# Where eight late weight pieces are issued, and the order of the splits around them, in a hybrid HGRN2 and MoBA decoder step

## The chip, the cores and the metric

One core of one Trainium2 chip. The time is the device time of one execution in microseconds (us), the median of the runs of a kernel. The kernel before: 727.5 us, median of 3 runs (726.82 to 733.27).

## The reference, cut to what matters

One decoder layer for a prompt of 256 tokens and for 8 sequences of 4 new tokens with 2048 cached positions each. The normed and modulated input h is multiplied by a wide matrix w_in (1024 x 5632), whose columns are the HGRN2 inputs, the attention q, k, v, and two gates ua and ub of 1024 columns each. The sampled tokens attend to cached pages:

```python
proj = jnp.dot(h, w_in)
hq, hf, hi, hg, aq, ak, av, ua, ub = jnp.split(proj, splits, axis=-1)
...
kmean = jnp.mean(kb.astype(jnp.float32), axis=2)
gate = jnp.einsum('bhqd,bnhd->bhqn', qh, kmean)
_, sel = lax.top_k(gate, ksel)
...
merged = jax.nn.sigmoid(ua) * jnp.dot(o_a, w_proj_a) + jax.nn.sigmoid(ub) * jnp.dot(o_b, w_proj_b)
```

The gates ua and ub are not needed before `merged`. The scores of every cached page are needed before the top 3 blocks can be chosen, and only then can probabilities and values follow. Behind them come w_out, and a SwiGLU layer with w_gu and w_down.

## The kernel before, in words

Every engine runs a list written out by hand, and semaphores tie the lists together. All big inputs pass through a ring of four slots of 1 MB (`ring`, NSLOT = 4). RING (L267 to L280) is the order of what goes through it: 24 parts of w_ada, 14 of w_in ("in"), then 32 units of four cached key pages ("key", 0 to 31), among which 8 pieces of w_in stand ("piece", 0 to 7, one after keys 3, 6, 9 and so on to 24), then four late w_in parts and 32 units of value pages. Entry n uses slot n % 4, so that all pieces share slot 0 with key 0 and key 28, and keys 1 to 27 share the other three slots.

**SP** walks the ring in order and issues the loads. Ahead of entry n it waits in `slot_free` (L326) until the user of entry n - 4 is done: for a key, its transpose on VectorE (`key_slots`); for a piece, its second split (`lo_split`). The loop from L362 on has no branch for a piece: SP passes over it. One key unit is a register load (L309) and four page DMAs (L315).

**GpSimd (POOL)** loads the pieces itself. `load_piece(i + 1)` (L499 to L506) is called at the end of `lo_k(i)` (L492), so that it waits for its own subtraction alone; `load_piece(0)` stands ahead of the first `scale_level`. POOL's list around it (L508 to L538) has `queries` (the block queries Wk), `diff` and `scale_level` (the HGRN2 decay levels), and `lo_k`.

**A piece** is 512 KB: 1024 rows and 128 columns of w_in for gate ub. ScalarE (ACT) rounds it to fp32r in `hi_k(i)` (L593 to L598), which waits for the landing and for `w_used` 28 + i, that is for the matmuls of the piece before. POOL computes the remainder in `lo_k(i)` (L495). TensorE (PE) runs the 24 matmuls of `dense_k(i)` (L1542 to L1549) with both. There is one buffer for wk_hi and one for wk_lo. ACT copies the sum out in `evac_k(i)`.

**Keys.** VectorE (DVE) transposes unit u in 32x32 blocks (`turn_keys`, L1114 to L1123) from the ring to KT, which has two buffers; PE multiplies it with the block queries (`cached_keys(u)`, L1610 to L1625). After the fourth unit of a sequence ACT copies the raw scores (`raw_scores`, L687), PE permutes them (`restrip`, L1630) after the first unit of the next sequence, and ACT copies them again (`scores`, L692). A helper on DVE, `keep`, takes one HGRN2 gram result (`gram(gi)` on PE, L1676) after units 6, 8 and so on to 20; `block_sums` follows units 6, 10, 14 and so on.

**PE's order** is written out in `between` (L1779 to L1790): after unit u, `gram(gi)` at u = 5, 7, ... 19, `hgrn_states` at u = 23, and `dense_k(i)` at u = 5 + 3i, behind a gram that has the same u. `restrip` comes ahead of both.

**After the keys** everything (late w_in parts, choice of blocks, probabilities, values) follows from the last key unit: SP loads the three late w_in parts into the slots of keys 28 to 30, and ACT's `hi_late(18, 0)` waits until all 32 units have been used.

ACT's list for the stage is L699 to L744.

Of the kernel before, what the change touches and what calls it, by code (L numbers as in the profile page):

```python
# [24 lines left out]
P = 128  # L25
D = 1024
# [20 lines left out]
NSLOT = 4  # L47
BK = 4
BC = 512
# [66 lines left out]
def build(nc, inp, out):  # L116
# [124 lines left out]
    def sem(name):  # L241

        if name not in made:
            made[name] = nc.alloc_semaphore(name)
        return made[name]
# [35 lines left out]
    B0 = len(RING)  # L281
    N_OF = {r: n for n, r in enumerate(RING)}
    BW = B0 - 22
    assert all(N_OF["piece", i] % NSLOT == N_OF["piece", 0] % NSLOT and RING[N_OF["piece", 0] - NSLOT] == ("key", 0) for i in range(NPC))
    assert BW % NSLOT == 0


    def in_slot(n):

        pages = ("key", "value")  # L290
        kinds = pages if RING[n][0] in pages else ("ada", "in")
        return sum(RING[m][0] in kinds for m in range(n % NSLOT, n + 1, NSLOT))

    def w_src(name, row, col, rows=BK * P, width=BC):
# [3 lines left out]
    def piece(n):  # L298
        return ring[:, n % NSLOT, 0:DT * P].rearrange("p (k n) -> p k n", n=P)
# [19 lines left out]
    with block:  # L319

        @block.sync
        def _(sp):
# [39 lines left out]
            for n in range(NA, N_OF["value", 16]):  # L362
                kind, i = RING[n]
                if kind == "in":
                    load_in(n)
                elif kind == "key":
                    pages = page_numbers(SPE, 4 * i, 4)
                    slot_free(n)
                    load_pages(sp, "cache_k", pages, n % NSLOT)
                elif kind == "value":  # L370
                    pages = page_numbers(SPE, i, 4, NPG)
                    slot_free(n)
                    load_pages(sp, "cache_v", pages, n % NSLOT)
                if RING[n] == ("value", 1):

                    sp.wait_ge(sem("kt_used"), NKU)
                    for g in range(4):
                        sp.dma_start(S0[:, 2 * g:2 * g + 2], inp["state_hgrn"][0, 2 * g:2 * g + 2].rearrange("b h d e -> d b h e")).then_inc(sem("s0_landed"), 16)
# [51 lines left out]
        def _(pool):  # L430
# [61 lines left out]
            def lo_k(i):  # L492

                pool.wait_ge(sem("hi_split"), 4 * NF + i + 1)
                pool.tensor_tensor(wk_lo[:, :, :], piece(N_OF["piece", i]), wk_hi[:, :, :].bitcast(F32), ALU.subtract).then_inc(sem("lo_split"), 1)  # L495
                if i + 1 < NPC:
                    load_piece(i + 1)

            def load_piece(i):  # L499

                n = N_OF["piece", i]
                if i == 0:
                    pool.wait_ge(sem("key_slots"), 1)
                else:
                    pool.wait_ge(sem("lo_split"), 4 * NF + i)
                pool.dma_start(piece(n), w_src("w_in", 0, 9 * BC + P * i, rows=D, width=P)).then_inc(sem("piece_landed"), 16)  # L506

            queries(0)  # L508
            queries(1)
# [2 lines left out]
            diff(0)  # L512
            diff(1)
            pool.wait_ge(sem("kin_ready"), 1)
            load_piece(0)
            scale_level(0)
            queries(2)
            queries(3)
# [4 lines left out]
            lo_k(1)  # L523
            diff(2)
            scale_level(2)
            lo_k(2)
            diff(3)
            scale_level(3)
            diff(4)
            lo_k(3)  # L530
            scale_level(4)
            diff(5)
            scale_level(5)
            diff(6)
# [18 lines left out]
        def _(act):  # L553
# [39 lines left out]
            def hi_k(i):  # L593

                n = N_OF["piece", i]
                act.wait_ge(sem("piece_landed"), 16 * (i + 1))
                act.wait_ge(sem("w_used"), 4 * NF + i)
                act.activation(wk_hi[:, :, :], piece(n), ACT.Copy).then_inc(sem("hi_split"), 1)  # L598

# [105 lines left out]
            act.activation(hks[:, :, :], ps[0:TSA, 6, :].rearrange("p (h d) -> p h d", h=HH), ACT.Copy)  # L705
            act.activation(hvs[:, :, :], ps[0:TSA, 7, :].rearrange("p (h d) -> p h d", h=HH), ACT.Copy).then_inc(sem("h_tok"), 1)
            raw_scores(0)
            hi_k(0)
            scores(0)
            hi_k(1)  # L710
            evac_k(0)
            raw_scores(1)
# [4 lines left out]
            level_exp(3)  # L717
            raw_scores(2)
            scores(2)
            hi_k(3)  # L720
            evac_k(2)
            level_exp(4)
            level_exp(5)
            raw_scores(3)
            hi_k(4)
            evac_k(3)
            scores(3)
            level_exp(6)
            hi_k(5)
            evac_k(4)  # L730
# [2 lines left out]
            hi_k(6)  # L733
            evac_k(5)
            raw_scores(5)
            hi_k(7)
            evac_k(6)
            scores(5)
            act.wait_ge(sem("d_done"), 1)
            act.activation(D0[:, :, :], ps[:, 2, :].rearrange("p (h d) -> p h d", h=HH), ACT.Copy).then_inc(sem("d0_ready"), 1)  # L740
            evac_k(7)
            raw_scores(6)
            scores(6)
            raw_scores(7)  # L744

# [72 lines left out]
            def hi_b(w, rows=BK):  # L818

                n = w + BW  # L820
                s = n % NSLOT
                before = sum(kind in ("ada", "in") for kind, _ in RING[s::NSLOT]) + (2 if w >= 52 else 0)
                hi(w, "w_landed", s, 16 * (before + (n - (B0 if w < 52 else 52 + BW)) // NSLOT + 1), w % 2, rows)

            act.wait_ge(sem("oa_ready"), HH)
# [633 lines left out]
        def _(pe):  # L1459
# [320 lines left out]
            for gi in range(8):  # L1780
                between[5 + 2 * gi] = [lambda gi=gi: gram(gi)]
            for i in range(8):
                between.setdefault(5 + 3 * i, []).append(lambda i=i: dense_k(i))
            for u in range(NKU):
                cached_keys(u)
                if u % 4 == 0 and u:
# [167 lines left out]
```

## Time and profile before

| | us |
|---|---|
| median of 3 runs | 727.5 |
| the profiled execution's own time | 726.82 |
| its span, first to last instruction | 725.0 |
| PE busy | 639.3 |
| DVE busy | 396.2 |
| ACT busy | 273.6 |
| POOL busy | 101.5 |

All rows give microseconds from the start of the span, unless a duration is marked as ns. A view of the chain of waits follows the last instruction back to what released it, step by step. A timeline row is: start, duration, engine, line, operation, out<-in, count, and in square brackets the idle time ahead of it with what ended it. SPq is the queue of SP, which issues and waits. L numbers are lines of the kernel before.

### The profile page before, as it was taken

The numbers are of one execution on the slowest core, as the hardware profiler recorded it, in microseconds if no ns is written. First come the engines' busy times: TensorE is split into PE (matmuls) and PEld (weight loads), VectorE is DVE, ScalarE is ACT, GpSimd is POOL, SyncE is SP. The second block draws the span as 40 slices with busy tenths as digits, with TensorE's granted clock in tenths as the row PEclk, the third lists the DMA queues.
The fourth block names the chain that finished last, engine by engine and source line by source line (L and its number), as shares of the span: only waits on it lengthen the run. The fifth ranks groups of instructions, "written<-read, shape, count | busy, mean of one in ns | idle before, by whom it ended". The sixth has DMA issues, their size and how long they took to land.

```text
span 725.0 us, 13025 instructions
## 1 busy us (share of the span) xinstructions
PE 639.3 (88%) x5219; PEld 535.1 (74%) x5219; DVE 396.2 (55%) x490; ACT 273.6 (38%) x391; POOL 101.5 (14%) x94
## 2 busy tenths in 40 slices
PE   3649999996988876899998689977999999999996
PEld 1238898875876764874233189967999999999996
DVE  0741475556888756764874056767554544543522
ACT  1242536256222212464122133544654646432421
POOL 2050002405678420000000000003000000000001
PEclk9859999999999997999788679989999999999998
DMA  8995946689999979879999987421545455545201
GB/s 323 393 346 208 349 175 225 224 289 344 312 340 305 308 257 369 233 237 328 352 305 320 335 285 226 143 96 53 181 145 182 142 170 172 174 146 174 88 1 66
DMA packets 95347, 168.94 MB, mean 233 GB/s; under 512 B 6513, under 2 KB 37929, under 8 KB 92098
## 3 DMA queue, kind: packets, MB, share of 16 engines
q1 hardware_dynamic: 88274, 158.66, 64.0%
q0 software_dynamic: 1872, 6.51, 2.8%
q10 hardware_dynamic: 5152, 3.08, 1.5%
q8 instruction: 35, 0.57, 0.3%
q14 instruction: 14, 0.11, 0.0%
HBM read 163.51 MB, written 4.72 MB: 232 GB/s over the span
## 4 chain that ended last, share of the span: by engine, by line
PE 62%; DMA 12%; SPq 9%; DVE 7%; POOL 4%; issue 3%; ACT 3%; POOLq 0%; ACTq 0%; DVEq 0%
PE ps L1463 17%; PE ps L1465 16%; PE ps L1464 16%; SPq L315 6%; DMA ring<-w_in 6%; SPq L309 3%; DMA ring<-w_ada 2%; PE ps L1474 2%; DMA ring<-cache_k 2%; PE ps L1623 2%; POOL wk_lo L495 2%; DMA ring<-cache_v 2%; PE ps L1642 1%; PE ps L1847 1%; DVE KT L1123 1%
## 5 line engine op out<-in xcount | busy, mean ns | idle before, releaser
L956 DVE TENSOR_TENSOR w_lo<-ring,w_hi 128x1024 fp32r<-128x1024 f32 (+1 forms) x112 | 135.0, 1231 | 122.2 <-ACT w_hi L576 122.1
L1463 PE MATMUL ps<-h_hi,w_hi 128*128 128x288 f32 x576 | 172.8, 300 | 12.4 <-POOL h_lo L448 6.6
L1464 PE MATMUL ps<-h_lo,w_hi 128*128 128x288 f32 x576 | 170.6, 296 | 0.0
L1465 PE MATMUL ps<-h_hi,w_lo 128*128 128x288 f32 x576 | 170.1, 295 | 0.0
L576 ACT ACTIVATE w_hi<-ring 128x1024 fp32r<-128x1024 f32 (+1 forms) x112 | 113.7, 1040 | 142.8 <-PE ps L1465 84.7
L1463 PEld LDWEIGHTS ps<-h_hi,w_hi 128*128 128x128 f32 x576 | 108.7, 189 | 20.0 <-issue 16.1
L1465 PEld LDWEIGHTS ps<-h_hi,w_lo 128*128 128x128 f32 x576 | 109.2, 190 | 0.0
L1464 PEld LDWEIGHTS ps<-h_lo,w_hi 128*128 128x128 f32 x576 | 108.9, 189 | 0.1
L1123 DVE STREAM_TRANSPOSE KT<-ring 128x2048 f32<-128x2048 f32 x32 | 73.2, 2298 | 21.6 <-DMA ring<-cache_k 12.6
L1623 PE MATMUL ps<-KT,Wk 128*32 128x128 f32 x1024 | 36.4, 288 | 20.4 <-DVE KT L1123 20.4
L1463 PE MATMUL ps<-f_hi,w_hi 128*128 128x288 f32 x176 | 53.0, 301 | 0.0
L1464 PE MATMUL ps<-f_lo,w_hi 128*128 128x288 f32 x176 | 52.6, 299 | 0.0
L1465 PE MATMUL ps<-f_hi,w_lo 128*128 128x288 f32 x176 | 52.5, 298 | 0.0
L1642 PE MATMUL ps<-ring,Pt 128*32 128x512 f32 x256 | 41.1, 735 | 10.8 <-DMA ring<-cache_v 10.7
L1623 PEld LDWEIGHTS ps<-KT,Wk 128*32 128x32 f32 x1024 | 28.1, 115 | 30.0 <-DVE KT L1123 16.9
L1474 PE MATMUL ps<-ring,cs 128*32 128x512 f32 x192 | 27.6, 676 | 13.9 <-DMA ring<-w_ada 13.9
L1465 PEld LDWEIGHTS ps<-f_hi,w_lo 128*128 128x128 f32 x176 | 33.8, 192 | 0.0
L1464 PEld LDWEIGHTS ps<-f_lo,w_hi 128*128 128x128 f32 x176 | 33.8, 192 | 0.0
L1463 PEld LDWEIGHTS ps<-f_hi,w_hi 128*128 128x128 f32 x176 | 33.7, 191 | 0.0
L1402 DVE TENSOR_TENSOR fu<-ps,fa 128x576 f32<-128x576 f32 x11 | 8.3, 758 | 44.0 <-PE ps L1465 24.5
L550 POOL TENSOR_TENSOR x1c<-yc,x1c 32x512 f32<-32x512 f32 x2 | 2.5, 1254 | 213.9 <-ACT yc L939 213.9
L544 POOL TENSOR_TENSOR h<-xT,gain 128x256 f32<-128x256 f32 x1 | 0.6, 642 | 223.7 <-DVE xT L1375 223.7
(323 smaller groups left out, 1083.1 us busy)
## 6 DMA issues: line engine op xcount, KB each, us to landing
ring<-cache_k SPq DMA_DIRECT2D x128, 256.0 KB, 4.7
ring<-cache_v SPq DMA_DIRECT2D x128, 256.0 KB, 3.9
ring<-w_ada SPq DMA_DIRECT2D x24, 1024.0 KB, 7.5
ring<-w_gu SPq DMA_DIRECT2D x44, 512.0 KB, 4.6
ring<-w_in SPq DMA_DIRECT2D x18, 1024.0 KB, 7.1
ring<-w_down SPq DMA_DIRECT2D x10, 1024.0 KB, 5.0
ring<-w_in POOLq DMA_DIRECT2D x8, 512.0 KB, 6.4
ring<-w_out SPq DMA_DIRECT2D x4, 1024.0 KB, 7.0
```

The lines of the kernel that those rows point to most:

```text
L309: return nc.values_load_multi_w_load_instructions(at, engines=[engine], min_val=0, max_val=pools["cache_k"].shape[1] - 1, skip_runtime_bou ...
L315: queue.dma_start(ring[:, s, q * 512:(q + 1) * 512], pools[pool][0, bass.ds(pg, 1), :, :].rearrange("o p n -> p (o n)"))\
L495: pool.tensor_tensor(wk_lo[:, :, :], piece(N_OF["piece", i]), wk_hi[:, :, :].bitcast(F32), ALU.subtract).then_inc(sem("lo_split"), 1)
L576: act.activation(w_hi[:, par, k, :], slot4(s)[:, k, :], ACT.Copy).then_inc(sem("hi_split"), 1)
L956: dve.tensor_tensor(w_lo[:, par, k, :], slot4(s)[:, k, :], w_hi[:, par, k, :].bitcast(F32), ALU.subtract).then_inc(sem("lo_split"), 1)
L1123: dve.transpose(KT[:, u % 2, :, :], ring[:, s, :].rearrange("p (g n) -> p g n", n=512)).then_inc(sem("key_slots"), 1)
L1463: pe.matmul(dst, h, x_hi, start=first, stop=False)
L1464: pe.matmul(dst, h, x_lo, start=False, stop=False)
L1465: return pe.matmul(dst, l, x_hi, start=False, stop=last)
L1474: ins = pe.matmul(ps[32 * i:32 * i + 32, ADA_BANK[g], :], cs[:, k, :], ring[:, n % NSLOT, i * BC:(i + 1) * BC], start=k == 0, stop=k == DT ...
L1623: ins = pe.matmul(ps[32 * a:32 * a + 32, b % 2, j * P:(j + 1) * P], Wk[:, b, m // 2, 2 * a + m % 2, :], KT[:, u % 2, :, c * 32:(c + 1) * 3 ...
L1642: ins = pe.matmul(ps[32 * q:32 * q + 32, g, :], Pt[:, 4 * g + q, i, :], ring[:, n % NSLOT, q * 512:(q + 1) * 512], start=i == 0, stop=False)
```

## The change

The pieces are loaded by SP, in their place in the ring, instead of by POOL. They use the slot's own semaphore `w_landed`, so the count of earlier loads in a slot includes them. `load_piece` is gone from POOL's list. `lo_k(2)` and `lo_k(3)` move behind `diff(3)` and `scale_level(4)`. On ACT `hi_k(0)`, `hi_k(4)` and `hi_k(7)` stand behind `scores(0)`, `scores(3)` and `scores(5)`, `level_exp(4)` ahead of `hi_k(3)`, and `raw_scores(6)` ahead of `evac_k(7)`. On PE every `dense_k(i)` stands one key unit later, at u = 6 + 3i.

```diff
@@ in_slot
-        kinds = pages if RING[n][0] in pages else ("ada", "in")
+        kinds = pages if RING[n][0] in pages else ("ada", "in", "piece")
@@ SP, the loop over the ring
                 if kind == "in":
                     load_in(n)
+                elif kind == "piece":
+                    slot_free(n)
+                    sp.dma_start(piece(n), w_src("w_in", 0, 9 * BC + P * i, rows=D, width=P)).then_inc(sem(f"w_landed{n % NSLOT}"), 16)
                 elif kind == "key":
...
-                elif kind == "value":
+                else:
@@ POOL
                 pool.tensor_tensor(wk_lo[:, :, :], piece(N_OF["piece", i]), wk_hi[:, :, :].bitcast(F32), ALU.subtract).then_inc(sem("lo_split"), 1)
-                if i + 1 < NPC:
-                    load_piece(i + 1)
-
-            def load_piece(i):
-
-                n = N_OF["piece", i]
-                if i == 0:
-                    pool.wait_ge(sem("key_slots"), 1)
-                else:
-                    pool.wait_ge(sem("lo_split"), 4 * NF + i)
-                pool.dma_start(piece(n), w_src("w_in", 0, 9 * BC + P * i, rows=D, width=P)).then_inc(sem("piece_landed"), 16)
...
             pool.wait_ge(sem("kin_ready"), 1)
-            load_piece(0)
             scale_level(0)
...
             diff(2)
             scale_level(2)
+            diff(3)
             lo_k(2)
-            diff(3)
             scale_level(3)
             diff(4)
+            scale_level(4)
             lo_k(3)
-            scale_level(4)
             diff(5)
@@ ACT
-                act.wait_ge(sem("piece_landed"), 16 * (i + 1))
+                act.wait_ge(sem(f"w_landed{n % NSLOT}"), 16 * in_slot(n))
...
             raw_scores(0)
+            scores(0)
             hi_k(0)
-            scores(0)
             hi_k(1)
...
             scores(2)
+            level_exp(4)
             hi_k(3)
             evac_k(2)
-            level_exp(4)
             level_exp(5)
             raw_scores(3)
+            scores(3)
             hi_k(4)
             evac_k(3)
-            scores(3)
             level_exp(6)
...
             raw_scores(5)
+            scores(5)
             hi_k(7)
             evac_k(6)
-            scores(5)
             act.wait_ge(sem("d_done"), 1)
             act.activation(D0[:, :, :], ps[:, 2, :].rearrange("p (h d) -> p h d", h=HH), ACT.Copy).then_inc(sem("d0_ready"), 1)
+            raw_scores(6)
             evac_k(7)
-            raw_scores(6)
             scores(6)
...
-                before = sum(kind in ("ada", "in") for kind, _ in RING[s::NSLOT]) + (2 if w >= 52 else 0)
+                before = sum(kind in ("ada", "in", "piece") for kind, _ in RING[s::NSLOT]) + (2 if w >= 52 else 0)
@@ PE
-                between.setdefault(5 + 3 * i, []).append(lambda i=i: dense_k(i))
+                between.setdefault(6 + 3 * i, []).append(lambda i=i: dense_k(i))
```

An assertion on the ring's layout is dropped as well; it makes no instruction.

## Rows read from the trace of the kernel before

**Rows 1.** The page's 40 equal slices of the span (18.1 us each).

```profile
PEclk9859999999999997999788679989999999999998
DMA  8995946689999979879999987421545455545201
```

**Rows 2.** Chain of waits, 176 to 290 us: start, duration, what.

```profile
231.88 2.33 POOL wk_lo L495
...
234.49 6.11 DMA ring<-w_in
240.62 1.07 ACT wk_hi L598
...
262.29 2.36 POOL wk_lo L495
264.80 0.33 SPq L315
...
271.13 6.18 DMA ring<-cache_k
277.33 0.93 DVE KT L1123
```

**Rows 3.** SP's own waits, 160 to 290 us: total us, times, longest.

```profile
SPq L315 <- DVE KT L1123: 32.5, 19, 3.6
SPq L315 <- POOL wk_lo L495: 6.9, 1, 6.9
```

**Rows 4.** Sums by stretch: busy us (count) of PE, PEld, DVE, ACT, POOL; PEclk, DMA share, GB/s.

```profile
163.00:285.00 122.00, 98.32 (x1454) 81.94 (x1452) 90.60 (x58) 35.02 (x50) 63.43 (x52) 0.94 0.94 319
187.60:191.03 3.43, 3.43 (x30) 3.26 (x32) 3.32 (x3) 0.00 (x0) 0.08 (x1) 1.00 1.04 377
```

**Rows 5.** POOL's timeline, 130 to 290 us.

```profile
179.36 2.35 POOL L495 TENSOR_TENSOR wk_lo<-ring,wk_hi 128x1024 fp32r<-128x1024 f32 x1
182.01 0.93 POOL L506 DMA_DIRECT2D ring<-w_in  x1 [0.30 <-POOL wk_lo L495]
192.26 2.37 POOL L495 TENSOR_TENSOR wk_lo<-ring,wk_hi 128x1024 fp32r<-128x1024 f32 x1 [4.58 <-ACT wk_hi L598]
```

**Rows 6.** ACT's timeline, 150 to 300 us.

```profile
183.99 0.60 ACT L692 ACTIVATE S<-ps 128x512 f32<-128x512 f32 x1 [5.39 <-PE ps L1630]
```

**Rows 7.** DVE's timeline, 158 to 312 us.

```profile
177.56 2.31 DVE L1123 STREAM_TRANSPOSE KT<-ring 128x2048 f32<-128x2048 f32 x1 [1.70 <-DMA ring<-cache_k]
189.23 2.29 DVE L1123 STREAM_TRANSPOSE KT<-ring 128x2048 f32<-128x2048 f32 x1
194.94 1.33 DVE L1147 COPY_PREDICATED hA<-lvl,ps 128x1024 f32<-128x1024 uint8 x1 [0.44 <-PE ps L1676]
271.04 2.31 DVE L1123 STREAM_TRANSPOSE KT<-ring 128x2048 f32<-128x2048 f32 x1 [4.53 <-DMA ring<-cache_k]
274.64 2.31 DVE L1123 STREAM_TRANSPOSE KT<-ring 128x2048 f32<-128x2048 f32 x1 [1.29 <-DMA ring<-cache_k]
```

**Rows 8.** PE's timeline, 158 to 312 us.

```profile
180.02 1.93 PE L1623 MATMUL ps<-KT,Wk 128*32 128x128 f32 x32 [3.03 <-DVE KT L1123]
192.84 2.05 PE L1676 MATMUL ps<-hx 128*128 128x128 f32 x16
200.09 1.08 PE L1623 MATMUL ps<-KT,Wk 128*32 128x128 f32 x32
213.96 1.12 PE L1630 MATMUL ps<-raw,const 128*128 128x512 f32 x2
```

**Rows 9.** DMA issues over the whole span, KB each, median us to landing.

```profile
ring<-w_gu SPq DMA_DIRECT2D x44, 512.0 KB, 4.6
ring<-w_in POOLq DMA_DIRECT2D x8, 512.0 KB, 6.4
```

**Rows 10.** The line of SP's four state loads, 512 KB in rows of 512 bytes.

```profile
L378 SPq DMA_DIRECT2D S<-state_hgrn x4: 425/1176/3356, 292.6 to 297.3; - x4
```

**Rows 11.** PE's line of `hgrn_states`, grouped, 170 to 285 us.

```profile
L1687 PE MATMUL ps<-hvtok,hktok 128*128 128x128 f32 x16 | 3.5, 405 | 0.0
```

More of the change, by code:

```diff
@@ L283, in build @@
     BW = B0 - 22
-    assert all(N_OF["piece", i] % NSLOT == N_OF["piece", 0] % NSLOT and RING[N_OF["piece", 0] - NSLOT] == ("key", 0) for i in range(NPC))
     assert BW % NSLOT == 0
```

## The prediction

> **What bounds the kernel now.** I read the slices of the page first. The keys run from slice 9 to slice 15; TensorE's clock is at its full 2.4 GHz for most of them and the DMA engines are busy in nearly all [rows 1]. The sums by stretch say how full: from 163 to 285 us the DMA share is 0.94 at 319 GB/s, PE is busy 98 of 122 us and DVE 91 [rows 4]. No engine is at its limit throughout, so the waits between them decide, and the chain of waits names them. Its last third is a lap round one piece: POOL's subtraction ends, the next piece lands 6.11 us after its issue, ACT rounds it for 1.07, POOL subtracts for 2.36, and round again. The subtraction of piece 4 ends at 234.2 and that of piece 7 at 264.65: 30.4 us for three laps, 10.1 each [rows 2]. Then SP issues key 28, which uses the same slot. Its transpose starts at 271.04, that of key 29 at 274.64 and that of key 30 at 277.33, each released by its landing [rows 2, 7]. Everything later (late w_in parts, choice of blocks, values) hangs on the last keys. So the question of the case is: when does `lo_k(7)` end, which frees the slot of key 28? Now it is 264.65. What moves this moves the end of the kernel by as much, for behind it the chain goes through PE, ACT and DVE again with nothing beside it to absorb a shift.
>
> The wait on the pieces is cheap for SP now: SP waited once for `lo_k`, 6.9 us, ahead of key 28, and 19 times for a transpose, at most 3.6 us [rows 3]. SP runs past the pieces. The load of a piece waits on POOL, where only POOL's own list stands behind it.
>
> **The change, part by part.**
>
> *The load moves from POOL to SP.* Removed: eight issues of 0.93 us and about 0.3 of wait ahead of them on POOL [rows 5]. The new issue costs SP about what one of its others does, 0.33 us [rows 2]. The landing gets shorter: 512 KB came 6.4 us after a POOL issue (median), 4.6 after an SP issue for w_gu [rows 9]. A bare lap would be 0.1 + 4.6 + 1.07 + 2.36 + 0.1 = 8.2 instead of 10.1, and three laps 5.7 shorter. The Trainium skill (DMA: Bandwidth & Descriptors, Latency and other measured facts) has the first byte of a hardware-generated DMA at about 0.6 us and of a software one at about 1 us. By that figure, an estimate, three laps would gain 1.2 us. What hides the gain is the next part.
>
> *SP now waits in order.* This is the step that I think decides. Piece i + 1 may only be issued when `lo_k(i)` has ended (its slot), and keys 3i + 7 onward stand behind it in SP's list. Before, key 3i + 7 asked only for the transpose of key 3i + 4. These are the two times: for i = 0 that transpose ended at 179.87 [rows 7] and `lo_k(0)` at 181.71 [rows 5]; for i = 1, 191.5 and 194.63 [rows 5, 7]. Later `lo_k` trails by more, for keys kept flowing while piece 4 waited behind decay levels. So with the old times already each such key would go later. But the new order also makes a loop that did not exist: `lo_k(i)` frees keys 3i + 7 to 3i + 9; PE comes to `dense_k(i + 1)` only after key 3i + 9; `hi_k(i + 2)` waits for that; `lo_k(i + 2)` for `hi_k(i + 2)`. Two pieces make one round of this loop.
>
> *One round, from the end of lo_k(i) to the end of lo_k(i + 2).* Landing: keys 28 to 30 came to an idle DMA, the first page issued at 264.80, the third key's transpose starting at 277.33, 12.5 us for three keys [rows 2]. The 512 KB of the piece go ahead of them in the same queue; at the spacing of keys, 2.7 to 3.6 us per megabyte [rows 2, 7], that is 1.4 to 1.8, say 1.7. With 0.2 for SP: 14.4. Then transpose 2.3 [rows 7], scores of the unit 1.1 [rows 8], gram 2.0 where the unit is 9 or 15 [rows 8], dense_k 3.45 [rows 4], rounding 1.07 and subtraction 2.36 [rows 2], and 0.2 between engines: 24.9 without a gram, 26.9 with.
>
> *The start.* `hi_k(0)` now stands behind `scores(0)`, which starts at 183.99 and takes 0.60 [rows 6]. So it ends at about 185.6 and `lo_k(0)` at 188.0, 6.3 us after the 181.71 of before [rows 5]. POOL's queries, which now stand in front of nothing late, don't care. Before, this order had slack (it was not on the chain); now keys 7 to 9 stand behind it.
>
> *The rounds, summed.* `lo_k(0)` 188.0. `lo_k(2)`: a round with a gram, 26.9, and 0.9 because DVE's `keep(1)` (1.33 us [rows 7]) waits for the gram after late key 7 and stands ahead of key 9's transpose: 215.8. `lo_k(4)`: a round with a gram, `keep(4)` ahead of key 15 for 0.5, and `scores(3)`, now ahead of `hi_k(4)`: one more unit's scores 1.1, restrip 1.1 [rows 8], copy 0.6: 30.1, so 245.9. `lo_k(6)`: no gram at unit 21, but `keep(7)` ahead of its transpose, 1.1: 26.0, so 271.9. The last one is no full round. Key 24's slot comes free with key 21's transpose at 245.9 + 14.4 + 1.1 + 2.3 = 263.7. Four pages into a queue with work ahead take 6.2 (key 28's time from first page to transpose [rows 2, 7]): 269.9, transpose to 272.2. `hgrn_states` (3.5 us [rows 11]) holds PE until about 274.3, then the scores of unit 24 1.1, restrip 1.1, dense_k(6) 3.45: 280.0; rounding, subtraction and gaps 3.6: `lo_k(7)` 283.6. Against 264.65 that is **+19 us**. Key 28 then lands 6.2 after its issue as before and all behind it shifts by 19.
>
> *Clock.* After 3.03 us of idleness PE's next 32 matmuls took 1.93 us instead of 1.08 [rows 8]: the low level of 1.2 GHz. In each round PE has such a gap while keys land, in front of work on the loop. One instance costs 0.85 for the unit; all 6.5 us of PE work of a round at half speed would be 6.5 more. I take 1 us in all and keep 6 more for the range.
>
> *The other moves.* `diff(3)` ahead of `lo_k(2)` and `scale_level(4)` ahead of `lo_k(3)` feed the grams sooner; in my schedule POOL has time (63 of 122 us busy [rows 4]) and the grams wait for keys, so 0, with up to 1 us either way. `dense_k` one unit later is counted in the loop. `raw_scores(6)` ahead of `evac_k(7)` spares 0.4 at most. The counts of semaphores cost nothing.
>
> *Bounds.* From below: a piece after the median 4.6 [rows 9], then the keys at their fastest, 2.7 each [rows 2, 7], no wait for a keep, `hgrn_states` beside the landing. A round is then 23.4 or 25.4, plus 2.8 for `scores(3)`: 188.0, 213.4, 241.6, 265.0, and the last part gives `lo_k(7)` at 274.6, +10. Below that I see nothing but a landing that no row shows; a gain is excluded as long as SP really waits. From above: 19, and 6 of clock, and SP held in the issue: state loads with the same 512-byte rows took 0.43 to 3.36 us to issue [rows 10]. Seven pieces at 1.2 (the median) make 8: +33. I take +20, because the landing of three keys from a standstill is the nearest row and is exactly what happens here.
>
> **Sum.** The profiled execution took 726.8, 1.8 more than its span of 725.0. 726.8 + 20 = 746.8; the median of the runs is 0.7 above the profiled execution, so 747.
>
> **The rivals.** *Faster: the shorter landing wins.* Mechanism: in the tail the lap of a piece is the chain. If SP reaches piece i + 1 just as `lo_k(i)` ends and the keys behind it weren't needed yet, the laps into pieces 5 to 7 save 1.9 each, and the one into piece 4 as much if it comes onto the chain: 7.6, so 719. This is also what the Trainium skill would make one expect (DMA: Bandwidth & Descriptors, Issuing engine by pattern: a simple load goes to Sync, hardware generation is generally faster). It decides where `lo_k(i)` ends ahead of the transpose of key 3i + 4. For it: the tail is really bound by that lap [rows 2]. Against: `lo_k` trails the transpose already at i = 0 and 1, and `dense_k` now needs three keys from behind the gate. Chance 0.06. *Within 1%.* The loop closes, but a piece and three keys land in less than the 12.7 of my lower bound, say 10, which takes 3 off each of the rounds: +7 or less, 727 to 734. For it: SP needs only some 2 us for a key's four issues, so that SP is not the limit. Against: three keys alone, from idle, took 12.5 [rows 2]. Chance 0.08. *Much slower.* The clock stays low through the rounds, or SP is held at each piece's issue: the upper terms come in, 14 more, about 761. For it: rows 8 and 10. Against: after the one slow instance the next gram was at full speed again, 2.05 us [rows 8], and a piece comes alone, where the long issues came four in a row. Chance 0.13. *The forecast*, 735 to 756: chance 0.73.
>
> Within 1% (7.3 us) is about what a measurement of this kernel can't tell from no change. Slower by more: 0.73 + 0.13 = 0.86; same 0.08; faster 0.06. The range 733 to 760 leaves out the first rival, most of the second and about half of the third, some 2 in 10.
>
> **What would show it.** SP's waits: the one on `lo_k` becomes eight, with tens of us in all. `lo_k(0)` ends near 188, then the distances alternate, long (about 17 to 19) and short (8 to 12), and `lo_k(7)` ends at 280 to 286. The DMA share of the keys falls from 0.94 to some 0.82. Key 28's transpose starts near 290. From there to the end all is as before. A piece lands 4 to 5 us after its issue. Wrong it would be if `lo_k` ended ahead of SP at each piece, so that SP doesn't wait, or if the keys' landing after a gate were much below 12 us.

## The result and the profile after

The changed kernel takes 753.0 us (median of 4 runs, 750.96 to 754.58), against 727.16 for the kernel before beside it (4 runs). The ratio is 1.0336, with a 95% interval of 1.0273 to 1.0398. Every ratio in this document is taken from the fast runs of both kernels, measured beside each other, so it differs a little from the quotient of two medians (here 1.0355). The profiled execution took 751.95 us; its span is 750.1, where that of before was 725.0. So 25.1 us are to be found between the two traces.

The page's 40 slices of the changed kernel (18.75 us each) show where to look:

```profile
PEclk9859999998797977799978959999999999999998
DMA  8895946678758488977999998550464546445301
```

In slices 9 to 15 (counted from 0) the DMA row reads 8758488 where before it read 9999979 [rows 1], and the clock of TensorE shows sevens and eights where there were nines. I call the stretch from the transpose of key 1 to the transpose of key 28 the key stage. These are its sums, for the kernel before and then for the changed one (stretch and length, then busy us and count of PE, PEld, DVE, ACT and POOL, granted clock, DMA share, GB/s):

```profile
166.80:271.00 104.20, 87.25 (x1296) 73.45 (x1293) 79.38 (x51) 32.77 (x45) 62.47 (x51) 0.95 0.92 310
```

```profile
170.50:299.30 128.80, 92.01 (x1239) 76.38 (x1237) 79.85 (x52) 31.82 (x43) 55.93 (x44) 0.84 0.75 253
```

DVE and ACT do nearly the same work in both. POOL does 6.5 us less, as the seven issues of this stretch are gone. The stage is 24.6 us longer, the DMA engines stand still for more of it, and the clock is down from 0.95 to 0.84. The rest of the 25.1 is small: the stage begins 3.7 us later, keys 28 to 31 take 1.9 more, and 5.1 come back from the end of the last key's transpose to the end of the kernel.

Who waits? SP's own waits, 160 to 315 us, total, times and longest:

```profile
SPq L367 <- POOL wk_lo L497: 38.5, 6, 11.8
...
SPq L314 <- POOL wk_lo L497: 1.6, 1, 1.6
```

L367 is the issue of a piece. SP stood there for 38.5 us, for `lo_k` of the piece before; in the kernel before it had one such wait, 6.9 us, ahead of key 28 [rows 3]. The chain of waits (start, duration, what) shows one turn of the loop:

```profile
187.67 1.06 ACT wk_hi L588
188.79 2.36 POOL wk_lo L497
191.17 0.39 SPq L367
...
193.61 5.71 DMA ring<-cache_k
199.35 2.32 DVE KT L1113
201.72 1.94 PE ps L1613 x32
203.65 3.14 PE ps L1666 x16
...
216.77 1.07 ACT wk_hi L588
217.90 2.39 POOL wk_lo L497
220.31 0.39 SPq L367
...
222.75 6.17 DMA ring<-cache_k
228.94 2.32 DVE KT L1113
231.31 1.93 PE ps L1613 x32
233.25 3.68 PE ps L1666 x16
```

POOL's `lo_k` is followed at once by the issue of a piece, then by a key, its transpose, its scores, the gram, and in the end by the next `lo_k` of the same kind. Before, the chain went round one piece and no key stood in it from 231.88 to 264.80 [rows 2]. The eight `lo_k` on POOL's timeline give the dates that the prediction forecast (start, duration; in brackets the idle time ahead and its releaser):

```profile
188.79 2.35 POOL L497 TENSOR_TENSOR wk_lo<-ring,wk_hi 128x1024 fp32r<-128x1024 f32 x1 [5.71 <-ACT wk_hi L588]
196.85 2.34 POOL L497 TENSOR_TENSOR wk_lo<-ring,wk_hi 128x1024 fp32r<-128x1024 f32 x1 [1.01 <-ACT wk_hi L588]
217.90 2.38 POOL L497 TENSOR_TENSOR wk_lo<-ring,wk_hi 128x1024 fp32r<-128x1024 f32 x1 [2.18 <-ACT wk_hi L588]
228.61 2.35 POOL L497 TENSOR_TENSOR wk_lo<-ring,wk_hi 128x1024 fp32r<-128x1024 f32 x1
251.92 2.38 POOL L497 TENSOR_TENSOR wk_lo<-ring,wk_hi 128x1024 fp32r<-128x1024 f32 x1 [4.58 <-ACT wk_hi L588]
259.48 2.34 POOL L497 TENSOR_TENSOR wk_lo<-ring,wk_hi 128x1024 fp32r<-128x1024 f32 x1 [1.90 <-ACT wk_hi L588]
280.72 2.37 POOL L497 TENSOR_TENSOR wk_lo<-ring,wk_hi 128x1024 fp32r<-128x1024 f32 x1 [18.89 <-ACT wk_hi L588]
290.36 2.35 POOL L497 TENSOR_TENSOR wk_lo<-ring,wk_hi 128x1024 fp32r<-128x1024 f32 x1 [7.27 <-ACT wk_hi L588]
```

They end at 191.1, 199.2, 220.3, 231.0, 254.3, 261.8, 283.1 and 292.7: a short distance (7.5 to 10.7 us), then a long one (21.1, 23.3 and 21.3), and so on. In the kernel before the last one ended at 264.65.

Two things in this profile need a word before the experiments. The 3.7 us by which the stage begins later arise near 15 us, where both kernels are alike. TensorE's first 24 transposes, in the kernel before and in the changed one:

```profile
15.83 4.99 PE L1518 MATMUL ps<-const,xtok 128*128 128x128 f32 x24
```

```profile
14.93 6.95 PE L1508 MATMUL ps<-const,xtok 128*128 128x128 f32 x24
```

TensorE went over to its high clock earlier in one execution than in the other. I read that from the durations: in both traces eight matmuls of one kind take 1.93 or 1.94 us just ahead of these transposes and 1.06 behind them. In the 14 kernels profiled in this case the two things go together: the transposes take 4.99 to 5.05 us in the three that begin the stage at 166.6 to 166.9, and 6.95 in the eleven that begin it at 169.5 to 171.5. Three of those eleven time like the kernel before (`defer2`, `defer2_old` and `act_load` below). So I count this to the execution and not to the change, and compare stages by their lengths. And the 5.1 us at the end: 1.1 of them are between the keys and the values, 2.8 in the values, 1.2 behind them. The sums of the values, for the kernel before and the changed one:

```profile
311.50:414.70 103.20, 90.15 (x517) 38.98 (x520) 52.03 (x109) 29.98 (x67) 0.00 (x0) 0.83 0.93 315
```

```profile
340.60:441.00 100.40, 85.64 (x517) 37.59 (x519) 51.92 (x109) 29.96 (x67) 0.00 (x0) 0.88 0.95 321
```

The clock was 0.88 instead of 0.83 there, and PE was busy 4.5 us less with the same 517 matmuls. Nothing in the change touches this stage, and over the 14 profiles its length varies from 100.4 to 106.3 us with no pattern that I see (102.8 in `sp_load_only`, 105.0 in `sp_poolact` below). That is also a warning: one profile each can't tell two stages apart that differ by a few us.

### The profile page after: what moved, and what is told of

It is laid out like the page before. It is cut to its first block, busy times and chain, and to the rows that moved or that the text cites. A ratio compares the mean times of both kernels' runs of the same rounds, so it can differ in the third digit from the quotient of the medians.

```text
span 750.1 us, 13025 instructions
## 1 busy us (share of the span) xinstructions
PE 647.7 (86%) x5219; PEld 541.8 (72%) x5219; DVE 395.8 (53%) x490; ACT 273.7 (36%) x391; POOL 90.7 (12%) x86
## 4 chain that ended last, share of the span: by engine, by line
PE 64%; DVE 12%; DMA 11%; SPq 5%; ACT 3%; issue 3%; POOL 2%; POOLq 0%; ACTq 0%; DVEq 0%
PE ps L1453 16%; PE ps L1455 16%; PE ps L1454 16%; DMA ring<-cache_k 4%; SPq L314 4%; DMA ring<-w_in 4%; DVE KT L1113 4%; PE ps L1613 3%; DMA ring<-w_ada 2%; PE ps L1666 2%; PE ps L1464 2%; PE ps L1632 1%; PE ps L1837 1%; SPq L308 1%; POOL wk_lo L497 1%
## 5 line engine op out<-in xcount | busy, mean ns | idle before, releaser
L946 DVE TENSOR_TENSOR w_lo<-ring,w_hi 128x1024 fp32r<-128x1024 f32 (+1 forms) x112 | 134.1, 1224 | 122.3 <-ACT w_hi L566 122.2
L1113 DVE STREAM_TRANSPOSE KT<-ring 128x2048 f32<-128x2048 f32 x32 | 73.4, 2302 | 41.8 <-DMA ring<-cache_k 34.5
L1613 PE MATMUL ps<-KT,Wk 128*32 128x128 f32 x1024 | 42.1, 316 | 39.6 <-DVE KT L1113 39.5
L1613 PEld LDWEIGHTS ps<-KT,Wk 128*32 128x32 f32 x1024 | 31.4, 126 | 50.4 <-DVE KT L1113 40.9
L1632 PE MATMUL ps<-ring,Pt 128*32 128x512 f32 x256 | 38.8, 696 | 11.4 <-DMA ring<-cache_v 11.4
L1464 PE MATMUL ps<-ring,cs 128*32 128x512 f32 x192 | 29.9, 729 | 13.7 <-DMA ring<-w_ada 13.7
L1392 DVE TENSOR_TENSOR fu<-ps,fa 128x576 f32<-128x576 f32 x11 | 8.3, 757 | 44.1 <-PE ps L1455 24.6
```

Source lines behind the costliest of these rows:

```text
L946: dve.tensor_tensor(w_lo[:, par, k, :], slot4(s)[:, k, :], w_hi[:, par, k, :].bitcast(F32), ALU.subtract).then_inc(sem("lo_split"), 1)
L1113: dve.transpose(KT[:, u % 2, :, :], ring[:, s, :].rearrange("p (g n) -> p g n", n=512)).then_inc(sem("key_slots"), 1)
L1392: dve.tensor_tensor(fu[:, :, :], ps[:, base + 2:base + 4, 0:T], fa[:, :, :], ALU.mult).then_inc(sem("fu_ready"), 1)
L1464: ins = pe.matmul(ps[32 * i:32 * i + 32, ADA_BANK[g], :], cs[:, k, :], ring[:, n % NSLOT, i * BC:(i + 1) * BC], start=k == 0, stop=k == DT ...
L1613: ins = pe.matmul(ps[32 * a:32 * a + 32, b % 2, j * P:(j + 1) * P], Wk[:, b, m // 2, 2 * a + m % 2, :], KT[:, u % 2, :, c * 32:(c + 1) * 3 ...
L1632: ins = pe.matmul(ps[32 * q:32 * q + 32, g, :], Pt[:, 4 * g + q, i, :], ring[:, n % NSLOT, q * 512:(q + 1) * 512], start=i == 0, stop=False)
```

## The experiments

The theory at the start: SP's wait for `lo_k` gates the keys behind it, and with `dense_k` behind three gated keys this closes a loop of two pieces. The rivals: the new orders on PE, ACT and POOL cost it by themselves; or the low clock; or the loads, in rows of 512 bytes, slow the keys down merely by being in SP's queue. Each kernel was timed beside the kernel before on the same chip. The comparisons came in three groups, in which the kernel before had medians of 729.26 (19 runs), 729.43 (23) and 729.52 us (9); the expectations follow this order: the first group is `orders_only`, `sp_load_only`, `fill_idle` and `defer2`, the second `hi0_back`, `dense5`, `defer2_old` and `act_load`, the third the other four. This table has the results. The stage is read from one profile each, SP's waits are those for `lo_k`, ahead of pieces and of key 28 together.

| kernel | ratio to before (95%) | key stage, us | SP waits for lo_k, us |
|---|---|---|---|
| before | | 104.2 | 6.9 |
| after | 1.0336 (1.0273 to 1.0398) | 128.8 | 40.1 |
| orders_only | 1.0016 (0.9979 to 1.0053) | 105.6 | 6.7 |
| sp_load_only | 1.0144 (1.0088 to 1.0201) | 113.8 | 34.3 |
| defer1 | 1.0097 (1.0065 to 1.0129) | 112.8 | 32.3 |
| defer2 | 0.9999 (0.9962 to 1.0037) | 104.6 | 17.3 |
| fill_idle | 1.0289 (1.0201 to 1.0377) | 122.2 | 41.7 |
| sp_hi0 | 1.0200 (1.0129 to 1.0271) | 120.4 | 41.8 |
| sp_pe6 | 1.0153 (1.0082 to 1.0223) | 115.5 | 38.3 |
| sp_poolact | 1.0219 (1.0165 to 1.0273) | 120.0 | 42.4 |
| hi0_back | 1.0221 (1.0169 to 1.0273) | 119.9 | 41.9 |
| dense5 | 1.0306 (1.0264 to 1.0348) | 126.0 | 42.4 |
| defer2_old | 0.9966 (0.9936 to 0.9996) | 103.9 | 8.2 |
| act_load | 1.0027 (0.9996 to 1.0057) | 106.6 | 6.7 |

**The two halves apart.** `orders_only` has all the new orders on PE, ACT and POOL, and the pieces are still loaded by POOL. `sp_load_only` is the opposite: the loads on SP, with every order as it was.

```diff
@@ orders_only, against before: POOL's load_piece stays
-                between.setdefault(5 + 3 * i, []).append(lambda i=i: dense_k(i))
+                between.setdefault(6 + 3 * i, []).append(lambda i=i: dense_k(i))
             scale_level(2)
+            diff(3)
             lo_k(2)
-            diff(3)
...
@@ sp_load_only, against before: all orders stay
+                elif kind == "piece":
+                    slot_free(n)
+                    sp.dma_start(piece(n), w_src("w_in", 0, 9 * BC + P * i, rows=D, width=P)).then_inc(sem(f"w_landed{n % NSLOT}"), 16)
```

> The kernel before with all the new orders on PE, ACT and POOL, but the pieces still loaded by POOL. My theory (the loop closed by SP's in-order wait on the subtraction, through three keys): without SP's wait the keys flow, so the new orders cost only the later start of lo_k(0) (6 us) as far as it reaches key 28: 728 to 735 us. Rival 1 (the orders cost by themselves, the loader doesn't matter): 745 us or more. Rival 2 (loads in 512-byte rows on SP's queue slow the keys): 727 to 730.

> The kernel before with the pieces loaded by SP in ring order, and the old orders on PE, ACT and POOL. My theory: the loop is closed, but through two keys instead of three, and lo_k(0) ends 6 us earlier; a round from lo_k(i) to lo_k(i + 2) is about 22 to 24 us instead of 29, so lo_k(7) ends near 265 to 270: 727 to 736 us. Rival 1 (orders alone): 719 to 727, since the shorter landing is then a gain. Rival 2 (512-byte rows on SP's queue): 745 or more, DMA share of the keys no lower than before.

The orders alone cost nothing that can be measured (1.0016, stage +1.4 us). The load alone costs 1.44%, and 9.6 us in the stage; its median of 737.43 us lies just above the 727 to 736 that I had expected. SP's waits and the sums of the stage in `sp_load_only` have the same marks as the full change, only fainter:

```profile
SPq L367 <- POOL wk_lo L497: 30.7, 7, 10.6
...
SPq L314 <- POOL wk_lo L497: 3.6, 1, 3.6
```

```profile
166.90:280.70 113.80, 91.53 (x1291) 77.00 (x1293) 79.67 (x52) 32.15 (x44) 55.79 (x44) 0.91 0.83 284
```

The two halves don't add up: 0.2% and 1.4% alone, 3.4% together. The orders cost something only when SP gates the keys by them. SP's total wait is no measure of the price: with 34 to 42 us of it the stage is anything from 113.8 to 128.8 (table). What seems to count is what the keys behind the gate are needed for.

**Opening the gate.** If the wait in SP's list is the cause, it must help to issue each piece behind one or two of the keys that it held up, with everything else as in the changed kernel. The piece still waits for `lo_k`, in the same slot. Piece 0, which waits for no `lo_k`, stays where it is.

```diff
+            late = {}
...
                 elif kind == "piece":
-                    slot_free(n)
-                    sp.dma_start(piece(n), w_src("w_in", 0, 9 * BC + P * i, rows=D, width=P)).then_inc(sem(f"w_landed{n % NSLOT}"), 16)
+                    pass
...
+                if kind == "piece":
+                    late[n + (0 if i == 0 else 2)] = n
+                if n in late:
+                    m = late.pop(n)
+                    slot_free(m)
+                    sp.dma_start(piece(m), w_src("w_in", 0, 9 * BC + P * RING[m][1], rows=D, width=P)).then_inc(sem(f"w_landed{m % NSLOT}"), 16)
```

This is `defer2`; `defer1` has a 1 for the 2.

> The changed kernel, but SP issues each piece after piece 0 two keys later in its list (slots unchanged), so that keys 3i + 7 and 3i + 8 no longer stand behind lo_k(i). My theory: only key 3i + 9 stays gated; a round loses about 5 us of landing, with a piece that itself goes later, lo_k(7) ends 8 to 18 us earlier: 735 to 745 us. Rival 1 (orders) and rival 2 (512-byte rows) say no change: 751 to 755.

> The changed kernel with each piece issued one key later in SP's list. Between the changed kernel (1.0336, three keys behind the gate) and two keys later (0.9999): by the number of gated keys on the loop a round loses one landing (3 us), one transpose where it is exposed (2.3) and a clock drop: 8 to 14 us less than the changed kernel, 1.014 to 1.023. A rival in which the gate is all or nothing would put it within 2 us of one of the two.

The ratio falls from 1.0336 to 1.0097 and to 0.9999, the stage from 128.8 to 112.8 and to 104.6, which is that of before (104.2). Both did better than I had expected: I had thought that part of the loss would stay with two keys ahead. The whole loss of the change hangs on the place of seven issues in SP's list. The rival of the 512-byte rows falls too, for in `defer2` the same eight loads go through the same queue. SP's waits for `lo_k` in `defer2`, and the sums of its stage:

```profile
SPq L381 <- POOL wk_lo L503: 10.7, 4, 3.7
...
SPq L314 <- POOL wk_lo L503: 6.6, 1, 6.6
```

```profile
170.70:275.30 104.60, 88.54 (x1290) 75.03 (x1289) 79.63 (x51) 32.32 (x44) 55.88 (x44) 0.92 0.91 310
```

What an open gate looks like is seen best in the DMA engines' share of the same 140 us, 160 to 300, in 40 slices of 3.5 us. First the changed kernel, then `defer2_old` (below), whose transpose of key 28 starts at 274.1:

```profile
DMA  6699999007999958039979853006999957349999
```

```profile
DMA  5689999889999969989997799999991699999959
```

The zeros in the first row are the gates: 184.5 to 191.5, about 216 to 220, 247.5 to 254.5. Each ends with a `lo_k` (191.1, 220.3, 254.3). The fourth, ahead of 283.1, is the 3 and the 4. Behind each of the four, DVE stands for 6.3 to 7.2 us until the next key lands.

**The clock.** The changed kernel's clock is 0.84 in the stage, and units behind a gap take 1.94 us instead of 1.08. `fill_idle` adds matmuls into an unused part of PSUM, whose result nobody reads, in four of the gaps, sized to end about when the key comes. The wait for `kept` in the edit makes sure that DVE has read what an earlier gram left in the same bank of PSUM.

```diff
@@ PE, ahead of the wait for key unit u
+                if u in (7, 19):
+                    pe.wait_ge(sem("kept"), {7: 1, 19: 7}[u])
+                for _ in range({7: 50, 13: 36, 19: 48, 25: 24}.get(u, 0)):
+                    pe.matmul(ps[:, 6, 256:512], h_hi[:, 0, 0:P], h_hi[:, 0, 0:TP], start=True, stop=True)
```

> The changed kernel with matmuls of no use (50, 36, 48 and 24, into columns of bank 6 that nothing reads) ahead of key units 7, 13, 19 and 25, where PE idles behind the gate. Theory with a clock term: the units, grams and dense_k behind the four gaps run at full clock, units with a gram take 3.1 us instead of 4.5 to 5.6; 5 to 8 us less than the changed kernel, 745 to 748. Rival (the rounds are long by landing and DVE alone): the same as the changed kernel within 2 us, 751 to 755.

The stage goes from 128.8 to 122.2, 6.6 us less although PE has more to do, and its mean granted clock from 0.84 to 0.95. The ratio fell by less, to 1.0289, and the two intervals overlap, so the timed runs don't prove it; the traces show how it comes about. PE's timeline after the first gate, in the changed kernel and in `fill_idle`:

```profile
201.72 1.94 PE L1613 MATMUL ps<-KT,Wk 128*32 128x128 f32 x32 [6.10 <-DVE KT L1113]
203.58 3.21 PE L1666 MATMUL ps<-hx 128*128 128x128 f32 x16
206.72 1.08 PE L1613 MATMUL ps<-KT,Wk 128*32 128x128 f32 x32
```

```profile
194.75 5.91 PE L1612 MATMUL ps<-h_hi 128*128 128x256 f32 x48
200.99 1.08 PE L1617 MATMUL ps<-KT,Wk 128*32 128x128 f32 x32 [0.32 <-DVE KT L1113]
202.00 2.05 PE L1670 MATMUL ps<-hx 128*128 128x128 f32 x16
```

After 6.10 us of idleness the 32 matmuls of a key took 1.94 and the gram 3.21; behind the filler 1.08 and 2.05, the full clock. The 2 us go on into DVE, for `keep` waits for the gram, and key 9's transpose stands behind `keep`. DVE's timeline, the changed kernel and then `fill_idle`:

```profile
206.83 1.34 DVE L1137 COPY_PREDICATED hA<-lvl,ps 128x1024 f32<-128x1024 uint8 x1 [2.45 <-PE ps L1666]
208.06 4.48 DVE L1113 STREAM_TRANSPOSE KT<-ring 128x2048 f32<-128x2048 f32 x2
```

```profile
204.09 1.33 DVE L1137 COPY_PREDICATED hA<-lvl,ps 128x1024 f32<-128x1024 uint8 x1 [0.46 <-PE ps L1670]
205.31 2.30 DVE L1113 STREAM_TRANSPOSE KT<-ring 128x2048 f32<-128x2048 f32 x1
```

Key 9 had landed at 204.80 in the one and at 204.20 in the other, so it lay for 3.3 and 1.1 us. For keys 15 and 21 the trace gives 3.9 and 4.8, against 1.9 and 1.5. So the clock makes the gate dearer and is no cause beside it: with the clock at 0.95, as in the kernel before, the stage of `fill_idle` is still 18.0 us longer, and in `defer2`, where the gate is open, the clock is 0.92.

**Which of the orders.** Five kernels, each one step from a neighbour. `dense5` is the changed kernel with `dense_k` back at its old unit; `hi0_back` is the changed kernel with `hi_k(0)` back ahead of `scores(0)`; `sp_poolact` has both back. `sp_hi0` and `sp_pe6` go from the other side: they are `sp_load_only` with one of the two moved.

```diff
@@ dense5, and sp_pe6 the other way round
-                between.setdefault(6 + 3 * i, []).append(lambda i=i: dense_k(i))
+                between.setdefault(5 + 3 * i, []).append(lambda i=i: dense_k(i))
@@ hi0_back, and sp_hi0 the other way round
-            scores(0)
             hi_k(0)
+            scores(0)
```

> The changed kernel with PE's order undone alone: dense_k(i) at u = 5 + 3i. My theory: two keys instead of three stand in the loop, a round is about 3 us of landing and 3.4 us of transpose and scores shorter, three and a half rounds: 12 to 20 us less, 733 to 741, if scores(0) and scores(3) ahead of hi_k don't take it back. Rival (the place of dense_k doesn't matter, SP's wait alone does): 749 to 755.

> The changed kernel with one move undone: hi_k(0) stands ahead of scores(0) again. My theory: lo_k(0) ends 6 to 7 us earlier against the first keys, and the loop carries that to key 28: 744 to 749 us. Rival (the start is absorbed by a later wait, the rounds are set elsewhere): the same as the changed kernel, 751 to 755.

> Old orders and pieces on SP's queue (as sp_load_only, 1.0144 of before), and hi_k(0) behind scores(0) as in the change. My theory: the later start of lo_k(0) costs 6 to 9 us whenever keys stand behind lo_k: 743 to 748 us, ratio 1.023 to 1.027. Rival (it costs only together with the late dense_k): 1.014 to 1.017.

> As sp_load_only, with dense_k(i) at u = 6 + 3i alone added. If the third key in the loop is brought by PE's order: 5 to 10 us more than sp_load_only, ratio 1.021 to 1.028. If the orders on POOL and ACT (diff(3) ahead of lo_k(2), scores(3) and scores(5) ahead of hi_k) tie lo_k to the same key by another way, as dense5 suggests, then either alone suffices, and this one still costs most of it.

> The changed kernel with PE's order and hi_k(0) undone; so pieces on SP's queue and the other moves on POOL and ACT alone. If these moves close the loop through the third key by themselves: 5 to 8 us more than sp_load_only, near hi0_back (1.0221). If they cost nothing, as my prediction had it: 1.013 to 1.016, the same as sp_load_only.

`dense_k` one unit later, which my loop hung on, is worth 2.8 us of the stage when it is taken back (126.0 against 128.8), and 1.7 when it alone is added to the load (115.5 against 113.8). Neither is told from nothing by the ratios, and the four runs of `sp_pe6` lie as far apart as 737.05 and 745.60. I had expected 733 to 741 of `dense5`; it took 751.62. Of `sp_pe6` I had expected a ratio of 1.021 to 1.028, or most of that; it was 1.0153, so neither of my two readings held. The other three came out as expected. `hi_k(0)` is worth much more: 8.9 when taken back, 6.6 when it alone is added. Of the 8.9, 5.8 are the later end of `lo_k(0)`, counted from the start of the stage; the rounds from there to `lo_k(7)` are 3.4 longer as well (101.6 against 98.2), which I can't explain. One path from 104.2 to 128.8, by one profile each: the load +9.6; the other moves on POOL and ACT +6.2 (`sp_poolact`); `dense_k` −0.1 (`hi0_back` against `sp_poolact`); `hi_k(0)` +8.9. In another order the same parts get other shares.

Why does it not help to take `dense_k` back? The code has a second tie for three of the four `lo_k` in question. With `diff(3)` ahead of `lo_k(2)`, POOL can't do the latter before the gram of unit 9 has been read; `scores(3)` ahead of `hi_k(4)` needs unit 16; `scores(5)` ahead of `hi_k(7)` needs unit 24. For `lo_k(6)` there is none. In `dense5` the three full rounds are indeed 1.6, 2.9 and 2.9 us shorter than in the changed kernel, but the last lap, to `lo_k(7)`, is 5.1 longer (14.7 against 9.6): piece 7 landed at 281.4 and was rounded only at 288.3, right behind `scores(5)`. The tie of `scores(5)` is plain on ACT's timeline of `sp_poolact`, where piece 7 landed at 274.3, against that of `sp_load_only`:

```profile
280.81 0.60 ACT L682 ACTIVATE S<-ps 128x512 f32<-128x512 f32 x1 [7.85 <-PE ps L1620]
281.30 1.05 ACT L588 ACTIVATE wk_hi<-ring 128x1024 fp32r<-128x1024 f32 x1
```

```profile
270.64 1.06 ACT L588 ACTIVATE wk_hi<-ring 128x1024 fp32r<-128x1024 f32 x1 [5.71 <-PE ps L1455]
...
272.65 0.60 ACT L682 ACTIVATE S<-ps 128x512 f32<-128x512 f32 x1 [0.65 <-PE ps L1620]
```

In `sp_poolact` ACT waited 7.85 us for the scores and only then rounded the piece, 7 us after it had landed; in `sp_load_only` the rounding goes first. So each of these orders ties a `lo_k`, which opens a gate, to a key that itself stood behind an earlier gate. That is read from the code and, for `scores(5)`, from the trace; I haven't undone the ties one by one, and how the 6.2 us split over them is open.

**Can the landing be had without the gate?** The rival on the faster side said that the pieces land sooner from SP. `defer2_old` is `sp_load_only` with the edit of `defer2`: pieces issued by SP, old orders, and hardly a key behind a late wait (SP waits 2.3 us for `lo_k` ahead of pieces). `act_load` leaves SP's list as before and issues the pieces from ACT.

```diff
@@ act_load, against before; POOL's load_piece goes
+            def load_piece(i):
+                n = N_OF["piece", i]
+                if i == 0:
+                    act.wait_ge(sem("key_slots"), 1)
+                else:
+                    act.wait_ge(sem("lo_split"), 4 * NF + i)
+                act.dma_start(piece(n), w_src("w_in", 0, 9 * BC + P * i, rows=D, width=P)).then_inc(sem("piece_landed"), 16)
```

The eight calls stand in ACT's list ahead of `level_exp(0)` and behind `hi_k(0)`, `raw_scores(1)`, `evac_k(1)`, `evac_k(2)`, `level_exp(6)`, `raw_scores(4)` and `evac_k(5)`.

> The kernel before with the pieces on SP's queue, old orders, and each piece issued two keys later in SP's list. My theory: SP gets there when lo_k has ended or nearly so, no key is held long, and the lap of a piece is 8.2 us instead of 10.1; T28 3 to 6 us earlier than before: 721 to 726 us. Rival (a load on SP's queue costs the keys more than it saves): 728 or more.

> The kernel before, old orders, with the pieces issued from ACT's queue, each behind a wait for lo_k of the piece before. No key stands behind that wait, only ACT's own list. My theory: same lap of 8.2 us in the tail, 721 to 726 us, less if ACT's wait on POOL holds raw_scores or scores. Rival (any hardware load in 512-byte rows slows the keys): 728 or more.

Both missed what I expected of them, 721 to 726: 726.76 and 730.46 us. `defer2_old` is 0.34% below the kernel before, with an interval that ends just under 1, `act_load` is level with it. Its 730.46 us lie where the rival of its expectation had them, at 728 or more, but so does the kernel before beside it (729.43), and `defer2_old` speaks against that rival. The laps go with both results. From the start of `lo_k(4)` to that of `lo_k(7)` `defer2_old` needs 30.4 us (235.53 to 265.96), as the kernel before (231.83 to 262.29), and `act_load` 31.7. The rows of DMA issues, with the median from issue to landing last, for the changed kernel, `sp_load_only`, `defer2_old` and `act_load`:

```profile
ring<-w_in SPq DMA_DIRECT2D x8, 512.0 KB, 4.8
```

```profile
ring<-w_in SPq DMA_DIRECT2D x8, 512.0 KB, 4.5
```

```profile
ring<-w_in SPq DMA_DIRECT2D x8, 512.0 KB, 6.0
```

```profile
ring<-w_in ACTq DMA_DIRECT2D x8, 512.0 KB, 7.5
```

The short median landing, 4.5 to 4.8, comes with the gates. Inside the changed kernel this can be seen piece by piece: those issued at 191.2, 220.3 and 254.3, into a drained queue, landed in 4.0 us, those issued at 199.2 and 262.9, into one full of keys, in 7.3 and 6.8, and the two issued at 231.0 and 283.1 in 5.0 and 4.6. With the gate open the median is 6.0 from SP, 7.5 from ACT, and it was 6.4 from POOL [rows 9].

## Why the prediction came out as it did

The forecast was 747 us, slower, by a gate in SP's list. The measured 753.0 lies in its range of 733 to 760, and the mechanism was the one forecast. One term, the clock, was sized wrongly, the hinge of the loop was misjudged, and some misses cancelled by luck. Step by step:

*The gate.* Right, and shown by `defer1` and `defer2`. Of the eight waits of SP for `lo_k` seven are in the trace, 40.1 us in all; ahead of piece 6 SP came 1.1 us after `lo_k(5)` had ended.

*The start.* I had `lo_k(0)` end at 188.0; it ended at 191.1, and at 187.4 if the 3.7 us of the late start are taken off. Before it was 181.7. The reason given, `hi_k(0)` behind `scores(0)`, is borne out by `sp_hi0` and `hi0_back` (6.6 and 8.9 us in the stage, where I had 6.3; the second has 3.4 us in it that are not the start).

*Landing of a piece and three keys.* Forecast 14.4 us after `lo_k`; keys 9, 15 and 21 had landed 13.7, 14.0 and 13.6 after `lo_k(0)`, `lo_k(2)` and `lo_k(4)`. The row of keys from a standstill was the right one [rows 2], and the rival that held these four would land in 10 falls with it.

*The rounds.* Forecast 27.8, 30.1, 26.0 and 11.7, 95.6 in all; measured 29.1, 34.0, 28.8 and 9.6, 101.6 in all. In `fill_idle` they are 26.7, 31.7, 26.2 and 10.3, 94.9. So the sum without the clock was right to 0.7 us. In part that is luck: the single terms miss by −1.1, +1.6, +0.2 and −1.4 us, and the misses nearly cancel.

*The clock: this is the step that failed in size.* "I take 1 us in all and keep 6 more for the range". The difference between the changed kernel and `fill_idle` is 6.7 us in the rounds and 6.6 in the stage, where I had put 1; that is a little more than the 6 of my upper bound. I had argued from one instance of before, where a gap of 3.03 us cost only the unit behind it, and the next gram, behind a pause for other work, took 2.05 [rows 8]. In the changed kernel, after a gap of 6.10 the gram right behind the unit was slow as well (3.21), and so was the gram after the next gap (3.68, in the chain). The Trainium skill (TensorE: Matmul & The Clock Gate, HAM oscillation — how this bites in real kernels) describes this pattern, a loop in which short work alternates with a wait for a DMA and each turn starts at the low clock. The units first behind a gate agree: 1.94, 1.93 and 1.94 us at 201.72, 231.31 and 264.89, against 1.08 at the high level.

*"With nothing beside it to absorb a shift."* Missed by 5.1 us the other way, part of it the clock in the values, as shown above; and by 1.9 for the keys after 28. With the 3.7 of the start these happen to leave the sum at 25.1, where I had 20: 3.7 + 24.6 + 1.9 − 5.1.

*"The other moves", 0.* Perhaps too low; the runs leave it open. With `dense_k` at its old unit, the moves on POOL and ACT other than `hi_k(0)` cost 6.2 us on top of the load (`sp_poolact` against `sp_load_only`); with `dense_k` late, 4.4 (`hi0_back` against `sp_pe6`). Of these, 2.8 were in my sum, as `scores(3)` ahead of `hi_k(4)`; the rest is no more than single profiles scatter by. I had priced these moves by the time that POOL has left over, and didn't ask which of them stands between a late key and a `lo_k`.

*The hinge of the loop.* I took it to be the place of `dense_k`: that is wrong as the one cause. With `dense_k` where it was, the stage stays at 126.0 us, and the code shows why: the orders on POOL and ACT close the loop as well. The length of a round came out right although the hinge was not, because the other ties point to the same keys or to the next; that is luck as well.

*The faster rival.* Its premise, that a piece lands in 4.6 where 6.4 were needed, is true in the changed kernel by the median (4.8) and useless there; with the gate open it isn't true. My sum of 8.2 for a lap took a landing from a quieter stretch [rows 9] into a full queue. The rule of the Trainium skill that I had weighed (DMA: Bandwidth & Descriptors, Issuing engine by pattern), by which a simple load from Sync is generally the faster one, comes to 0.4 us in the medians here (6.0 against 6.4), where the two kernels also differ in what else was in flight. The same page of the Trainium skill (DMA: Bandwidth & Descriptors, Issuing engines are not separate DMA queues) has DMAs of all issuing engines run on the same DMA engines and interleave; the 7.5 us from ACT's queue fit that, in so far as a queue of its own brought the piece no shorter landing.

*The signs that I named.* SP's waits: yes. Short distances of 8 to 12: 7.5 to 10.7. Long ones of 17 to 19: 21 to 23, in part by the clock (16.9 to 20.9 in `fill_idle`). `lo_k(7)` between 280 and 286: 292.7, which is 289.0 without the late start. The DMA share 0.82: it was 0.75. Key 28 near 290: 299.3. A piece in 4 to 5 us: 4.8 as the median, but 6.8 and 7.3 for two of them.

## What to carry to other kernels

Before a load is moved into the list of an engine that issues in order, write down what it waits for and what stands behind it: here the wait was cheap on POOL, where nothing urgent followed, and on SP, where the keys followed, it cost 1.4% by itself and 3.4% with new orders that alone cost nothing, while two entries further down the same list it cost nothing that could be measured. An edit that undoes one tie and shows no change doesn't clear that tie, when another order makes the same one: try parts from both ends, added alone to the kernel before and taken from the one after. And a transfer's time measured with an empty queue isn't a promise for a full one.

## What the hardware showed unexpectedly

The same 512 KB landed in 4.0 us from SP with the queue drained; the medians with keys in flight were 6.0 (SP), 6.4 (POOL) and 7.5 (ACT). That ACT's queue was the slowest I can't explain. The low clock after gaps of 6 to 7 us added 6.6 us to a stage of 129, by one profile of each kernel, and matmuls of no use in the gaps took them away again. The clock's rise at the start of the program differed between executions (24 transposes took 4.99 or 6.95 us), and the key stage began 3.7 us later with the slower ones, which is half of the 1% that I took as the least that can be told from no change.
